# A hybrid decoder trunk on one core: the first copy of transposed probabilities on VectorE, a peak reduction later, and the first attention tile's first token half ahead of head 6

## The chip, the cores and the metric

The kernel runs on one core of a Trainium2 chip. The metric is the device time of one launch in microseconds, as the median of several runs. A core has TensorE (PE), VectorE (DVE), ScalarE (ACT), GpSimd (POOL) and SyncE (SP), each with its own stream of instructions worked through in the order in which it is written; they wait for each other by semaphores.

## The reference, cut to what matters

Two layers over 256 tokens of width 1024. The part that the change touches is the mixer of each layer:

```python
q, k, v, a, g = jnp.split(x @ w_in[l], cuts, axis=-1)
q = apply_rope(split_heads(q, B, S), cos, sin)
k = apply_rope(split_heads(k, B, S), cos, sin)
attn = moba_attention(q, k, split_heads(v, B, S))      # 8 heads of 64, causal
conv = conformer_conv(a, g, conv_w[l], ...)            # 512 channels
mixed = jnp.concatenate([attn, conv], axis=-1) @ w_out[l]
x = layer_norm(DEEPNORM_ALPHA * x + mixed, ln1_g[l], ln1_b[l])
ffn = peer_ffn(x, ...)
x = layer_norm(DEEPNORM_ALPHA * x + ffn, ln2_g[l], ln2_b[l])
```

With 256 tokens there is one block of keys, so attention is a causal softmax over at most 256 keys per head.

## The kernel before, in words

All weights come as a stream of tiles of 128 x 1024 float32 through a ring of four slots. The product of two float32 operands is made of three products of halves: ACT writes the high part of a tile (`head`, line 714), DVE the rest, raw minus high (`rest`, line 1168), and PE multiplies high by high, low by high and high by low (`tokens_by_tile`, lines 1956 to 1958; per token half of 128 that is six products of 512 columns for a tile). The tiles WO0 to WO0 + 7 are those of the output projection: WO0 to WO0 + 3 meet the four chunks of the convolution (`conv_project`), WO0 + 4 to WO0 + 7 the four pairs of heads (`last_tiles` with `attention_ready`). Every engine's order is written out by hand; nothing is rescheduled.

The attention of a layer goes head by head, and in pairs. On PE: `scores(pair)` (lines 2103, 2108); DVE finds the maxima of each row (`row_maxima`, line 1424); ACT makes the exponentials (`exps`, line 869), with their sums; DVE multiplies them by the reciprocal of the sum (`normalise`, lines 1433 to 1438, signal `pr_done`); PE transposes them into one PSUM bank, `pt_bank` (`probs_transposed`, line 2116, signal `pt_ps`); ACT copies that bank to `p_t` (line 857, signal `pt_done`). As there is one bank, the transposes of head g wait for `pt_done` of head g - 1. For a pair PE then makes the weighted values (`weighted_values`, lines 2130, 2132), ACT writes their high part (`pv_heads`, line 862) and DVE their rest (`pv_rests`, line 1444, signal `mix_lo`).

PE's order around the change: conv_project(0, 0); transposes of head 0; conv_project(0, 1); transposes of head 1; scores(1); conv_project(1, both); and so on. After head 5 come scores(3) and conv_project(3, both), then the transposes of head 6, weighted_values(2), the transposes of head 7, and `last_tiles`: for the first token half tile WO0 + 4, then weighted_values(3) and tile WO0 + 5, a small sum (`unit_sum(0)`), WO0 + 6 and WO0 + 7, then the second token half in two column halves. The signals `first_summed` and `half_summed` let DVE begin the layer norm (line 1276 is its sum with x). PE transposes the normed x and goes on with the tiles of the expert queries.

ACT's order around the change is this (`head(0, n)` is the high part of tile n):

```python
exps(1)
head(0, WO0 + 1)
probs_transposed(0)
conv_high(1)
probs_transposed(1)
...
probs_transposed(6)
pv_heads(2)
head(0, WO0 + 7)
probs_transposed(7)
```

Behind it follow a square of the first half-precision unit, pv_heads(3), a load of the activation table and the first half-precision tile (`half_head(0)`, line 724).

On DVE, `peak_of(0, ln1_g)` (line 1480) finds the largest absolute gain of the layer norm, `peak_of(1, ln1_b)` the largest shift. POOL waits for both (`peaks_found`, line 611) and makes powers of two from them in small steps (lines 612 to 617); DVE reads those at lines 1515 and 1518, behind `half_rest(0)` (line 1185), and POOL makes the scale of x from that, which ACT wants when it halves the normed x.

Of the kernel before, what the change touches and what calls it, by code (L numbers as in the profile page):

```python
# [29 lines left out]
P = 128  # L30
SEQ, D, DEPTH = 256, 1024, 2
HEADS, DH = 8, 64
# [13 lines left out]
CT = CW // P  # L46
PAIRS = HEADS // 2
HALF = D // 2
# [4 lines left out]
WO0 = QKV0 + 3 * (KC // 2)  # L53
# [4 lines left out]
RING = 4  # L58
# [115 lines left out]
def build(nc, x_in, stream, keys_t, conv_p, ln_p, rope, causal, x1_dram, out):  # L174
# [7 lines left out]
    with ctx:  # L182
# [73 lines left out]
        ln1_g, ln1_b = inside("ln1_g", 8192, [P, D]), inside("ln1_b", 12288, [P, D])  # L256
# [18 lines left out]
        p_t = inside("probs_t", 79872, [P, PROBS_RING, 3 * P])  # L275
# [59 lines left out]
        pt_bank, pv_bank = bank[4], bank[5]  # L335
# [29 lines left out]
        lo_done = [signal(f"lo_done{j}", TILES // RING) for j in range(RING)]  # L365
# [20 lines left out]
        pr_done, pt_ps = signal("probs_done", HEADS), signal("probs_t_ps", HEADS)  # L386
        pt_done, pv_ps = signal("probs_t_done", HEADS), signal("pv_ps", PAIRS)
        mix_hi, mix_lo = signal("mixed_hi", PAIRS), signal("mixed_lo", PAIRS)
# [308 lines left out]
        def _(act):  # L697
# [3 lines left out]
            for layer in range(DEPTH):  # L701
# [103 lines left out]
                for n in range(AG0, QKV0):  # L805
                    head(0, n + HI_LEAD)
                    c = (n - AG0) // 2
# [47 lines left out]
                def probs_transposed(g):  # L855
                    act.wait_ge(*pt_ps(layer, g + 1))
                    nc.scalar.activation(p_t[:, g % PROBS_RING, :], pt_bank[:, 0:3 * P], ACT.Copy)\
                      .then_inc(*pt_done.one)
# [48 lines left out]
                      .then_inc(*v_done.one)  # L907
                exps(1)
                head(0, WO0 + 1)
                probs_transposed(0)  # L910
                conv_high(1)
                probs_transposed(1)
                conv_high(2)
# [233 lines left out]
        def _(dve):  # L1147
            vec = nc.vector
# [12 lines left out]
            for layer in range(DEPTH):  # L1161
# [18 lines left out]
                def half_rest(f):  # L1180

                    n, slot = WQ0 + f, f // 2 % UNIT_SLOTS
                    dve.wait_ge(*hi_done(layer, n + 1))
                    here = half_parts(n)
                    vec.scalar_tensor_tensor(here[:, 1, :], raw_of(f), to_half[:, slot:slot + 1],  # L1185
                                             here[:, 0, :], ALU.mult, ALU.subtract)\
                       .then_inc(*lo_done[n % RING].one)
                    if f % 2 == 0 and 2 <= f // 2 + 1 < UNITS:
                        bound_of(f // 2 + 1)
                    if f // 2 + 2 == UNITS and f % 2:  # L1190
                        dve.wait_ge(*bound_made(layer, UNITS))
                        vec.tensor_reduce(w_unit[:, 2:3], bound[:, HC // 2:UNITS], X, ALU.max)\
                           .then_inc(*u_top.one)
# [196 lines left out]
                for m, count in enumerate(DVE_TAPS[0]):  # L1390
# [5 lines left out]
                    c = m // 2  # L1396
# [45 lines left out]
                def pv_rests(pair):  # L1442
                    dve.wait_ge(*mix_hi(layer, pair + 1))
                    vec.tensor_tensor(mixed[:, pair, 1, :], pv_bank[:, 0:SEQ],
                                      mixed[:, pair, 0, :].bitcast(f32), ALU.subtract)\
                       .then_inc(*mix_lo.one)
# [30 lines left out]
                def peak_of(n, table):  # L1477

                    dve.wait_ge(*ln1_in(layer, 2))
                    vec.tensor_reduce(x_peak[:, n:n + 1], table[:, :], X, ALU.max,  # L1480
                                      apply_absolute_value=True).then_inc(*peaks_found.one)
# [8 lines left out]
                    normalise(2 * pair + 1)  # L1490

                normalise(0)
                peak_of(0, ln1_g)
                normalise(1)
                rest(0, WO0 + 1)
                conv_rest(1)
# [13 lines left out]
                peak_of(1, ln1_b)  # L1510
                bound_of(0)
                pv_rests(PAIRS - 1)
                half_rest(0)
                dve.wait_ge(*w_made(layer, 1))
                vec.tensor_scalar(w_unit[:, 1:2].bitcast(u32), w_unit[:, 0:1].bitcast(u32),
# [321 lines left out]
        def _(pe):  # L1837
# [6 lines left out]
            for layer in range(DEPTH):  # L1844
# [103 lines left out]
                def tokens_by_tile(t, slot, stationary, chunks, banks, first, final):  # L1948

                    for n, (k, col, c) in enumerate(chunks):
                        dst, cols = banks[c][:, :], slice(col, col + HALF)
                        begin = first and n < len(banks)
                        end = final and n >= len(chunks) - len(banks)
                        mm(dst, stationary(0, t, k), hi[:, slot, cols], start=begin, stop=False)  # L1956
                        mm(dst, stationary(0, t, k), lo[:, slot, cols], start=False, stop=False)  # L1957
                        last = mm(dst, stationary(1, t, k), hi[:, slot, cols], start=False,  # L1958
                                  stop=end)
                    return last  # L1960
# [19 lines left out]
                def last_tiles(wait, stationary=None, behind_second=None):  # L1980


                    halves = [(0, 0, 0), (0, HALF, 1)]

                    def piece_of(t, j, chunks):

                        if stationary is None:
                            return half_tokens(t, j, [c for _, _, c in chunks], model_banks[t],
                                               j == 0, j == RING - 1)
                        return tokens_by_tile(  # L1990
                            t, j, lambda part, t, k: stationary(part, t, j), chunks,
                            model_banks[t], False, j == RING - 1)

                    for j in range(RING):
                        wait(j)
                        last = piece_of(0, j, halves)
                        if behind_second and j == 1:
                            behind_second()
                    last.then_inc(*first_summed.one)
                    for c in range(2):  # L2000
                        for j in range(RING):
                            last = piece_of(1, j, halves[c:c + 1])
                            if c == 1:
                                last.then_inc(*tile_used.one)
                            elif j == RING - 1:
                                last.then_inc(*half_summed.one)
# [4 lines left out]
                def mixed_part(part, t, k):  # L2011
                    return mixed[:, k, part, t * P:(t + 1) * P]

                model_banks = [[acc_banks[2 * t], acc_banks[2 * t + 1]] for t in range(TT)]
# [96 lines left out]
                def probs_transposed(g):  # L2111
                    pe.wait_ge(*pr_done(layer, g + 1))
                    if g >= 1:
                        pe.wait_ge(*pt_done(layer, g))
                    for c in range(3):
                        last = nc.tensor.transpose(pt_bank[:, c * P:(c + 1) * P],
                                                   pr[:, g % PROBS_RING, c * P:(c + 1) * P],
                                                   ident[:, :])
                    last.then_inc(*pt_ps.one)

                def weighted_values(pair):

                    if pair:
                        pe.wait_ge(*mix_lo(layer, pair))
                    for e in range(2):
                        g = 2 * pair + e
                        pe.wait_ge(*pt_done(layer, g + 1))
                        rows, cols = slice(DH * e, DH * e + DH), slice(g * DH, (g + 1) * DH)

                        mm(pv_bank[rows, 0:SEQ], v_sb[:, 0, cols],  # L2130
                           p_t[:, g % PROBS_RING, 0:2 * P], start=True, stop=False)
                        last = mm(pv_bank[rows, P:SEQ], v_sb[:, 1, cols],
                                  p_t[:, g % PROBS_RING, 2 * P:3 * P], start=False, stop=True)
                    last.then_inc(*pv_ps.one)

                def conv_project(c, t):
# [7 lines left out]
                    if t == TT - 1:  # L2144
                        last.then_inc(*tile_used.one)

                pe.wait_ge(*conv_out(layer, 2))
                pe.wait_ge(*acc_done(layer, 1))
                sums_of_chunks(0, acc)
# [14 lines left out]
                conv_project(0, 0)  # L2164
                pe.wait_ge(*v_done(layer, TT))
                for g in range(HEADS):
                    probs_transposed(g)
                    if g == 0:
                        conv_project(0, 1)
                    elif g % 2 == 0:  # L2170
                        weighted_values(g // 2 - 1)
                    elif g + 2 < HEADS:
                        scores(g // 2 + 1)
                        for t in range(TT):
                            conv_project(g // 2 + 1, t)


                def attention_ready(c):
                    n = WO0 + CT + c
                    if c == 1:  # L2180
                        weighted_values(PAIRS - 1)
                    pe.wait_ge(*mix_lo(layer, c + 1))
                    pe.wait_ge(*lo_done[n % RING](layer, n // RING + 1))

                last_tiles(attention_ready, lambda part, t, c: mixed_part(part, t, c),
                           lambda: unit_sum(0))
# [203 lines left out]
```

## Time and profile before

| | us |
|---|---|
| median of 3 runs | 1761.12 |
| lowest, highest | 1760.9, 1761.22 |
| profiled execution, whole time | 1761.4 |
| its span | 1759.4 |
| PE busy | 1745.8 (99%) |
| DVE busy | 1472.0 (84%) |
| ACT busy | 1323.9 (75%) |
| POOL busy | 458.0 (26%) |
| granted clock of PE, mean | 0.999 |

The profile is of one execution. Ends of PE's products are modelled and overlap the next start, so the distance between two starts, not the duration, is what a product takes; idle time that is given in brackets is what passed between the modelled end before and the start. In the page's chain of waits a step on the path that sets the end is put down to the engine that was at work in it. A DVE or ACT instruction has a measured start and end. The stretch of the change lies between 80 and 109 us in the first layer and again between 954 and 983 us in the second.

### The profile page before, as it was taken

What the parts mean: (1) busy time and instruction counts of PE and PEld (TensorE: products, weight loads), DVE (VectorE), ACT (ScalarE), POOL (GpSimd) and SP (SyncE); (2) the same over time, 40 slices, a digit from 0 to 9 for tenths busy, and PEclk for the clock granted to TensorE, in tenths of its full rate; (3) what the DMA queues carried; (4) which work ended last, traced back from release to release, by engine and by line L of the source; (5) the groups of instructions that cost most, each with busy time, mean ns of one, the idle gap of its engine ahead of it and who ended that gap; (6) DMA issues with size and microseconds to landing.
All of it is one profiled execution on the core that took longest, in us unless ns stands there. A gap on an engine that the chain in (4) does not pass through costs nothing.

```text
span 1759.4 us, 37807 instructions
## 1 busy us (share of the span) xinstructions
PE 1745.8 (99%) x14014; PEld 1371.3 (78%) x14014; DVE 1472.0 (84%) x2632; ACT 1323.9 (75%) x1773; POOL 458.0 (26%) x643
## 2 busy tenths in 40 slices
PE   8999999999999999999999999999999999999998
PEld 8779888899988888544487898888999888884443
DVE  8988989778878888787898799897877788877887
ACT  4689999888864445888746899998888644468885
POOL 0000011122224333555400100111222233335553
PEclk9999999999999999999999999999999999999999
DMA  7646565555545566666275556655555355757661
GB/s 256 209 156 213 195 202 193 191 188 181 184 131 175 178 238 229 228 203 203 87 223 181 177 196 203 203 192 193 184 180 184 133 178 167 261 205 239 203 204 37
DMA packets 96005, 333.52 MB, mean 190 GB/s; under 512 B 11680, under 2 KB 16032, under 8 KB 95648
## 3 DMA queue, kind: packets, MB, share of 16 engines
q1 hardware_dynamic: 88992, 317.51, 54.4%
q10 hardware_dynamic: 6912, 14.77, 2.7%
q8 instruction: 51, 0.84, 0.2%
q14 instruction: 50, 0.41, 0.1%
HBM read 328.20 MB, written 4.03 MB: 189 GB/s over the span
## 4 chain that ended last, share of the span: by engine, by line
PE 92%; DVE 5%; ACT 2%; DMA 1%; issue 0%; DVEq 0%; SPq 0%; ACTq 0%
PE bank L1889 14%; PE bank L1891 14%; PE bank L1890 14%; PE bank L1956 8%; PE bank L1958 8%; PE bank L1957 8%; PE bank L1972 6%; PE bank L1974 6%; PE bank L1976 6%; PE bank L2239 3%; DVE lo L1168 2%; DVE conv_acc L1344 1%; PE bank L2046 1%; PE bank L2197 1%; DMA raw<-in_stream 1%; ACT probs L869 0%
## 5 line engine op out<-in xcount | busy, mean ns | idle before, releaser
L1891 PE MATMUL bank<-xt_half,half_tiles 128*128 128x256 f16 x2272 | 619.3, 273 | 0.0
L1890 PE MATMUL bank<-xt_half,half_tiles 128*128 128x256 f16 x2272 | 619.1, 272 | 0.0
L1889 PE MATMUL bank<-xt_half,half_tiles 128*128 128x256 f16 x2272 | 619.0, 272 | 0.0
L1185 DVE SCALAR_TENSOR_TENSOR half_tiles<-raw,to_half,half_tiles 128x1024 f16<-128x1024 f32 x280 | 357.6, 1277 | 79.9 <-ACT half_tiles L724 78.5
L714 ACT ACTIVATE hi<-raw 128x1024 fp32r<-128x1024 f32 x184 | 194.5, 1060 | 235.2 <-PE bank L1958 195.2
L724 ACT ACTIVATE half_tiles<-raw,to_half 128x1024 f16<-128x1024 f32 x280 | 319.5, 1141 | 3.7 <-POOL to_half L606 3.4
L606 POOL TENSOR_SCALAR to_half<-unit_bound 128x1 int32<-128x1 int32 x144 | 59.4, 412 | 856.8 <-DVE unit_bound L1176 856.8
L732 ACT ACTIVATE squares_unread<-raw 128x2048 bf16<-128x2048 f32 x140 | 266.4, 1903 | 0.1
L1168 DVE TENSOR_TENSOR lo<-raw,hi 128x1024 fp32r<-128x1024 f32 x184 | 240.0, 1308 | 4.8 <-ACT hi L714 3.5
L1891 PEld LDWEIGHTS bank<-xt_half,half_tiles 128*128 128x128 f16 x2272 | 221.9, 98 | 26.1
L1889 PEld LDWEIGHTS bank<-xt_half,half_tiles 128*128 128x128 f16 x2272 | 222.0, 98 | 25.7
L1890 PEld LDWEIGHTS bank<-xt_half,half_tiles 128*128 128x128 f16 x2272 | 221.8, 98 | 24.0
L1956 PE MATMUL bank<-hi,w_split 128*128 128x512 f32 x512 | 203.4, 397 | 0.0
L1958 PE MATMUL bank<-hi,w_split 128*128 128x512 f32 x512 | 199.9, 390 | 0.0
L1957 PE MATMUL bank<-lo,w_split 128*128 128x512 f32 x512 | 199.3, 389 | 0.0
L658 POOL TENSOR_TENSOR w_split<-h,w_split 128x256 fp32r<-128x256 f32 x128 | 129.3, 1011 | 264.0 <-ACT w_split L1051 241.0
L1976 PE MATMUL bank<-half_tiles,w_half 128*128 128x512 f16 x512 | 194.1, 379 | 0.0
L1974 PE MATMUL bank<-half_tiles,w_half 128*128 128x512 f16 x512 | 194.1, 379 | 0.0
L1972 PE MATMUL bank<-half_tiles,w_half 128*128 128x512 f16 x512 | 194.1, 379 | 0.0
L996 ACT ACTIVATE h<-bank,from_half 128x256 f32<-128x256 f32 x256 | 119.7, 469 | 88.4 <-PE bank L1891 88.4
L1199 DVE SCALAR_TENSOR_TENSOR half_tiles<-v_raw,v_to_half,half_tiles 128x1024 f16<-128x1024 f32 x128 | 179.0, 1413 | 6.2 <-ACT half_tiles L1073 6.1
L1073 ACT ACTIVATE half_tiles<-v_raw,v_to_half 128x1024 f16<-128x1024 f32 x128 | 145.6, 1138 | 43.4 <-PE bank L1976 38.0
(259 smaller groups left out, 2761.6 us busy)
## 6 DMA issues: line engine op xcount, KB each, us to landing
raw<-in_stream SPq DMA_DIRECT2D x464, 512.0 KB, 3.7
v_raw<-in_stream SPq DMA_DIRECT2D x128, 512.0 KB, 4.2
early_raw<-in_stream SPq DMA_DIRECT2D x8, 512.0 KB, 4.7
shifted_u<-x_kept ACTq DMA_DIRECT2D x16, 142.0 KB, 5.2
ln_g<-in_ln_p ACTq DMA_DIRECT2D x4, 512.0 KB, 6.6
ln_b<-in_ln_p ACTq DMA_DIRECT2D x4, 512.0 KB, 9.0
keys_sb<-in_keys_t ACTq DMA_DIRECT2D x2, 1024.0 KB, 6.1
x_kept<-x ACTq DMA_DIRECT2D x4, 512.0 KB, 3.9
```

The source lines that it names most:

```text
L724: nc.scalar.activation(half_parts(n)[:, 0, :], raw_of(f), ACT.Copy, scale=to_half[:, slot_of(f)]).then_inc(*hi_done.one)
L1168: vec.tensor_tensor(lo[:, j, :], raw[:, j, :], hi[:, j, :].bitcast(f32), ALU.subtract).then_inc(*lo_done[j].one)
L1185: vec.scalar_tensor_tensor(here[:, 1, :], raw_of(f), to_half[:, slot:slot + 1], here[:, 0, :], ALU.mult, ALU.subtract)\
L1889: mm(dst, weight(0, slot, k), xt[:, k, 0, :], start=k == 0, stop=False)
L1890: mm(dst, weight(0, slot, k), xt[:, k, 1, :], start=False, stop=False)
L1891: last = mm(dst, weight(1, slot, k), xt[:, k, 0, :], start=False, stop=k == KC - 1)
L1956: mm(dst, stationary(0, t, k), hi[:, slot, cols], start=begin, stop=False)
L1957: mm(dst, stationary(0, t, k), lo[:, slot, cols], start=False, stop=False)
L1958: last = mm(dst, stationary(1, t, k), hi[:, slot, cols], start=False, stop=end)
L1972: mm(dst, w_half[:, slot, 0, tok], half_w[:, slot, 0, cols], start=first, stop=False)
L1974: mm(dst, w_half[:, slot, 0, tok], half_w[:, slot, 1, cols], start=False, stop=False)
L1976: last = mm(dst, w_half[:, slot, 1, tok], half_w[:, slot, 0, cols], start=False, stop=final)
```

## The change

ACT's copy of head 0's transposed probabilities is made by DVE, between `normalise(0)` and `normalise(1)`, where `peak_of(0, ln1_g)` stood; it waits for PE's transposes of head 0. `peak_of(0, ln1_g)` moves behind `pv_rests(PAIRS - 1)`, ahead of `half_rest(0)`. On PE, the six products of tile WO0 + 4 with the first token half come out of `last_tiles` and stand ahead of the transposes of head 6, with their waits (`attention_ready(0)`, which is only moved up in the text). For the layer's other use of `last_tiles`, without a `stationary`, nothing changes.

```diff
--- before.py
+++ after.py
@@ -907,7 +907,6 @@
                       .then_inc(*v_done.one)
                 exps(1)
                 head(0, WO0 + 1)
-                probs_transposed(0)
                 conv_high(1)
                 probs_transposed(1)
                 conv_high(2)
@@ -1490,7 +1489,8 @@
                     normalise(2 * pair + 1)
 
                 normalise(0)
-                peak_of(0, ln1_g)
+                dve.wait_ge(*pt_ps(layer, 1))
+                vec.tensor_copy(p_t[:, 0, :], pt_bank[:, 0:3 * P]).then_inc(*pt_done.one)
                 normalise(1)
                 rest(0, WO0 + 1)
                 conv_rest(1)
@@ -1510,6 +1510,7 @@
                 peak_of(1, ln1_b)
                 bound_of(0)
                 pv_rests(PAIRS - 1)
+                peak_of(0, ln1_g)
                 half_rest(0)
                 dve.wait_ge(*w_made(layer, 1))
                 vec.tensor_scalar(w_unit[:, 1:2].bitcast(u32), w_unit[:, 0:1].bitcast(u32),
@@ -1991,7 +1992,7 @@
                             t, j, lambda part, t, k: stationary(part, t, j), chunks,
                             model_banks[t], False, j == RING - 1)
 
-                    for j in range(RING):
+                    for j in range(0 if stationary is None else 1, RING):
                         wait(j)
                         last = piece_of(0, j, halves)
                         if behind_second and j == 1:
@@ -2143,6 +2144,13 @@
                                           model_banks[t], c == 0, False)
                     if t == TT - 1:
                         last.then_inc(*tile_used.one)
+
+                def attention_ready(c):
+                    n = WO0 + CT + c
+                    if c == 1:
+                        weighted_values(PAIRS - 1)
+                    pe.wait_ge(*mix_lo(layer, c + 1))
+                    pe.wait_ge(*lo_done[n % RING](layer, n // RING + 1))
 
                 pe.wait_ge(*conv_out(layer, 2))
                 pe.wait_ge(*acc_done(layer, 1))
@@ -2164,6 +2172,10 @@
                 conv_project(0, 0)
                 pe.wait_ge(*v_done(layer, TT))
                 for g in range(HEADS):
+                    if g == HEADS - 2:
+                        attention_ready(0)
+                        tokens_by_tile(0, (WO0 + CT) % RING, lambda part, t, k: mixed_part(part, t, 0),
+                                       [(0, 0, 0), (0, HALF, 1)], model_banks[0], False, False)
                     probs_transposed(g)
                     if g == 0:
                         conv_project(0, 1)
@@ -2174,13 +2186,6 @@
                         for t in range(TT):
                             conv_project(g // 2 + 1, t)
 
-
-                def attention_ready(c):
-                    n = WO0 + CT + c
-                    if c == 1:
-                        weighted_values(PAIRS - 1)
-                    pe.wait_ge(*mix_lo(layer, c + 1))
-                    pe.wait_ge(*lo_done[n % RING](layer, n // RING + 1))
 
                 last_tiles(attention_ready, lambda part, t, c: mixed_part(part, t, c),
                            lambda: unit_sum(0))
```

## Rows read from the trace of the kernel before

**Rows 1.** The page, part 4: shares of the chain that ended last, by engine.

```profile
PE 92%; DVE 5%; ACT 2%; DMA 1%; issue 0%; DVEq 0%; SPq 0%; ACTq 0%
```

**Rows 2.** Timeline of PE: start us, us, engine, line, operation, count [idle before <- releaser].

```profile
81.08 0.55 PE L2116 MATMUL bank<-ident,probs 128*128 128x128 f32 x3
...
82.61 0.40 PE L1958 MATMUL bank<-hi,mixed 128*128 128x512 f32 x1
83.30 0.52 PE L2116 MATMUL bank<-ident,probs 128*128 128x128 f32 x3 [0.29 <-ACT probs_t L857]
...
84.75 0.48 PE L1956 MATMUL bank<-hi,mixed 128*128 128x512 f32 x1
```

**Rows 3.** Timeline of ACT, the copy of head 0's transposed probabilities.

```profile
82.64 0.52 ACT L857 ACTIVATE probs_t<-bank 128x384 f32<-128x384 f32 x1
```

**Rows 4.** Timeline of DVE around heads 0 and 1, and at head 6.

```profile
80.75 1.21 DVE L1480 TENSOR_REDUCE x_peak<-ln_g 128x1 f32<-128x1024 f32 x1
81.88 0.15 DVE L1433 RECIPROCAL small<-small 128x2 f32<-128x2 f32 x1
...
82.81 1.22 DVE L1168 TENSOR_TENSOR lo<-raw,hi 128x1024 fp32r<-128x1024 f32 x1 [0.19 <-ACT hi L714]
83.95 0.42 DVE L1450 TENSOR_TENSOR mixed<-conv_squares,mixed 128x256 fp32r<-128x256 f32 x1
...
98.30 0.17 DVE L1433 RECIPROCAL small<-small 128x2 f32<-128x2 f32 x1 [0.25 <-ACT probs L869]
```

**Rows 5.** Groups of DVE by form: busy us, mean ns | idle before.

```profile
L1230 DVE COPY v_sums<-bank 128x512 f32<-128x512 f32 x8 | 5.1, 683 | 0.2
...
L1689 DVE CAST i_t<-bank 128x256 f16<-128x256 f32 x12 | 4.3, 415 | 0.0
```

**Rows 6.** Timeline of PE around heads 6 and 7.

```profile
98.40 0.39 PE L1957 MATMUL bank<-lo,mixed 128*128 128x512 f32 x1
98.63 0.39 PE L1958 MATMUL bank<-hi,mixed 128*128 128x512 f32 x1
99.11 0.55 PE L2116 MATMUL bank<-ident,probs 128*128 128x128 f32 x3
...
100.69 0.48 PE L1956 MATMUL bank<-hi,mixed 128*128 128x512 f32 x1
...
102.25 0.69 PE L2130 MATMUL bank<-probs_t,v 128*64 128x256 f32 x4
```

**Rows 7.** Timeline of ACT around heads 6 and 7.

```profile
99.69 0.49 ACT L857 ACTIVATE probs_t<-bank 128x384 f32<-128x384 f32 x1 [0.62 <-PE bank L2116]
100.52 0.38 ACT L862 ACTIVATE mixed<-bank 128x256 fp32r<-128x256 f32 x1 [0.34 <-PE bank L2132]
100.80 1.05 ACT L714 ACTIVATE hi<-raw 128x1024 fp32r<-128x1024 f32 x1
...
101.75 0.48 ACT L857 ACTIVATE probs_t<-bank 128x384 f32<-128x384 f32 x1
```

**Rows 8.** Timelines of ACT and DVE between pairs 0 and 2.

```profile
88.95 0.38 ACT L862 ACTIVATE mixed<-bank 128x256 fp32r<-128x256 f32 x1 [0.34 <-PE bank L2132]
...
92.44 0.17 DVE L1433 RECIPROCAL small<-small 128x2 f32<-128x2 f32 x1 [0.41 <-ACT probs L869]
```

**Rows 9.** Timeline of DVE ahead of the layer norm.

```profile
106.89 1.28 DVE L1185 SCALAR_TENSOR_TENSOR first_half_tile<-early_raw,to_half,first_half_tile 128x1024 f16<-128x1024 f32 x1 [1.59 <-ACT first_half_tile L724]
...
108.16 0.14 DVE L1518 TENSOR_SCALAR x_peak<-x_peak 128x1 uint32<-128x1 uint32 x1
108.22 0.68 DVE L1276 SCALAR_TENSOR_TENSOR residual<-x,bank 128x512 f32<-128x512 f32 x1
```

**Rows 10.** Timeline of POOL (GpSimd), end of the chain on the peaks.

```profile
106.09 0.22 POOL L617 TENSOR_SCALAR x_peak<-x_peak 128x1 f32<-128x1 f32 x1
```

**Rows 11.** Timeline of PE in the second layer, head 1.

```profile
957.59 0.52 PE L2116 MATMUL bank<-ident,probs 128*128 128x128 f32 x3 [0.28 <-ACT probs_t L857]
```

**Rows 12.** Windows: stretch, length, busy PE PEld DVE ACT POOL, granted clock, DMA.

```profile
1752.60:1755.20 2.60, 0.00 (x0) 0.00 (x0) 2.50 (x6) 1.41 (x3) 0.00 (x0) 1.00 0.54 202
```

## The prediction

> **What bounds the kernel now.** The chain of waits comes first: TensorE (PE) carries 92% of the span, VectorE (DVE) 5% and ScalarE (ACT) 2% [rows 1]. Work moved between DVE and ACT is therefore worth something only where one of them holds PE. The change sits in one stretch that occurs once per layer, the attention heads and the projection around them, so I then read the timelines of PE, ACT and DVE side by side from 80 to 109 us. PE has two places there at which it is held.
>
> The first is at 83.30 us. The transposes of head 1 sat idle for 0.29 us and were released by ACT's copy of head 0's transposed probabilities [rows 2]. That copy began at 82.64, behind ACT's high part of a weight tile, and lasted 0.52 [rows 3]. PE's last product before it started at 82.61, and products of this kind follow each other by 0.23 us (98.40, 98.63), so its slot ended at 82.84. PE lost 83.30 - 82.84 = 0.46 us [rows 2, 6].
>
> The second is head 6. The last conv product ends its slot at 98.63 + 0.23 = 98.86, and the transposes of head 6 start at 99.11: 0.25 us lost to DVE's normalised probabilities. Behind them the first half of the attention tile (six products from 100.69) lies between the transposes of head 7 and the values product of the last pair, which starts at 102.25 [rows 6]. What ACT does meanwhile matters most: copy of head 6 at 99.69, high part of the values at 100.52, high part of a weight tile at 100.80 (1.05 us), and only then the copy of head 7 at 101.75, lasting 0.48 and so ending at 102.23 [rows 7]. The last values product starts 0.02 later. It is held by ACT, not by PE's own work: from the transposes of head 6 it is 102.25 - 99.11 = 3.14 us, whatever PE does in between, as long as that fits.
>
> **The change, part by part: the copy on DVE.** ACT loses one copy, and DVE gets one of 128x384 from PSUM. The nearest rows are the DVE copy of 128x512 with 683 ns and the cast of 128x256 with 415 ns [rows 5]; halfway is 0.55 us, which I take, with these two as ends. The transposes of head 0 start at 81.08 and need 0.55 us [rows 2], so the copy runs from 81.65. The peak reduction that stood here (80.75 to 81.96) is gone; before, normalising head 1 began at 81.88 [rows 4]. DVE starts an instruction some 0.08 before the last one's recorded end (peak at 80.75 + 1.21 against 81.88), so normalising now begins at 81.65 + 0.55 - 0.08 = 82.12, which is 0.24 later. On PE, 0.81 us lie between that reciprocal and the transposes (98.30 to 99.11 in the same pattern of head 6) [rows 4, 6]: 82.93 against 83.30, a gain of 0.37.
>
> Who is late next? The conv projection that started at 84.75 [rows 2] also needs DVE's low part and conv rest. Queued behind the DVE copy are normalising head 1 (0.67 us to the next start, to 82.79) and then the low part, which started at 82.81 after waiting for ACT, so it isn't delayed. The conv rest after it still starts at 83.95 and ends at 84.37 [rows 4]. PE without that would be there at 84.38, so it starts at about 84.42: the gain that passes on is 84.75 - 84.42 = **0.33 us**. A copy of 0.42 us gives the same, since the conv rest then decides; one of 0.68 delays it by about 0.11 and leaves 0.22.
>
> Does it last until head 6? PE is packed from 84.75 until the first values product is made. ACT takes the first values at 88.95 only when PE has made them, and runs without a break to the exponentials of the second next pair. DVE waited for those at 92.44 (idle 0.41) [rows 8], and PE waits for DVE. Each link starts from PE's earlier time, so I carry 0.33 through; conv_project(3) ends its last slot at 98.53.
>
> **The peak of the gain, later on DVE.** 1.21 us move to between the last values' rest and the first half-precision rest. DVE stood idle there for 1.59 us, waiting for ACT's first half tile [rows 9]. It fits, with 0.4 to spare, and costs nothing. Were that cover gone, it would cost up to 1.2 us. On GpSimd the peaks are wanted by a chain that had been done at 106.09 + 0.22, while DVE read it behind the half rest, at 108.16, just ahead of the sum at 108.22 [rows 9, 10]. It starts from the second peak, now the one moved. It ends about 1.2 us later relative to the rest, still some 0.6 before it is read.
>
> **The attention tile ahead of head 6.** Its six products take 6 x 0.23 = 1.38 us; its values are long there and DVE makes its low part ahead of the maxima of heads 6 and 7, so by the order of the code neither wait can hold. No DMA and no queue entry moves; SP waits on later counts of the same tile, raised after its second half as before. But PE's transposes of head 6 are now behind it: 98.53 + 1.38 = 99.91 instead of 99.11, **0.80 us later** (1.38, less the 0.25 wait it fills and the 0.33 won earlier; with the slow copy 1.38 - 0.25 - 0.22 = 0.91). DVE's probabilities are no longer late.
>
> Behind it, the 3.14 us to the last values product repeat, since copy, values, weight tile and copy stay in ACT's order. PE has less to put beside them: where the piece was, from 100.69 to 102.25, it now stands idle, 1.56 us from slot to slot and some 0.3 less in the profile, whose modelled ends reach beyond the slots. So the values product starts at 99.91 + 3.14 = 103.05 against 102.25: later by 0.80. Everything after shifts by it. ACT's squares and first half tile follow the same copy; DVE starts the layer norm's sums at 108.22 behind them [rows 9]; PE runs gapless from there to the norm. Nothing is won back: the piece was free where it stood, in ACT's shadow.
>
> The order on PE is the heart of this. At 83.30 PE stood still for a copy, although the scores behind it wanted nothing from it [rows 2]. The Trainium skill (TensorE: Matmul & The Clock Gate, "Step-by-step: what each phase is for") says the same: only weight loads are pulled ahead, "The MATMULs themselves stay in program order". By its opposite, products overtaking a waiting one, neither move would change PE and the sum would be only the first gain, below zero.
>
> **Sum.** The second layer shows the same pattern (idle 0.28 at 957.59) [rows 11]. So 2 x (1.38 - 0.25 - 0.33) = +1.6 us. The profiled execution has a span of 1759.4 and took 1761.4 us in all, 0.3 above the median of 1761.12; I apply the difference to the median: **1762.7 us**, +0.09%. A measurement of this kernel tells about 0.2% (3.5 us) from no change, so it comes out as none.
>
> **Rivals.**
> A. *The tile ahead is a gain.* If the last values product were held by PE's work and not by ACT's copy, moving the piece would merely fill the 0.25 us, and the two parts would give 2 x (-0.33 - 0.25) = -1.2 us: 1760.0. Even a partial version (late gap absorbed before the norm) ends near 1760.5. For it: PE is the bound of the kernel nearly everywhere. Against: the copy ends 0.02 us before the product starts. 6%.
> B. *The copy wins nothing.* If DVE's copy or its wait costs more than 0.9 us, or the 0.33 is lost on the way to head 6 to a link of ACT or DVE that doesn't move, the piece costs its full 1.38 - 0.25 = 1.13 per layer: 1763.4. 11%.
> C. *The new gap lowers the clock, slower by more than 0.2%.* Place: PE idle for 1.3 us before the last values product, twice. Once the granted clock falls to its lower level, 1.2 GHz, products take twice as long. For the 18 products that follow for the first half of the tokens, 4.1 us at 0.23 each, that is 4.1 more per layer: 1762.7 + 8.2 = 1770.9. It decides once the gap is long enough to bring the clock down. Against: the granted clock was still 1.00 over a 2.6 us stretch without any product at the end [rows 12]. The Trainium skill (TensorE: Matmul & The Clock Gate, "Why this matters for your kernels") warns of idle gaps between bursts of matmuls for this reason; the trace shows no fall at a gap of this size. With a fall the time would be 1770.9. 3%.
> D. *The peak, or its chain on GpSimd, isn't covered.* Then the norm starts up to 1.2 later per layer: 1765.1 at worst, over the bound for a change. 3%.
>
> **Numbers.** Forecast with its bounds (0.76 to 0.91 per layer is 1762.6 to 1762.9, and half a microsecond each way for stages further down): 77%. The range 1761.3 to 1763.8 holds forecast and B, and leaves out A, C and D. Faster by over 0.2% needs -3.5 us, for which I find no mechanism: 2%. Slower by over 0.2%: C, D and what I overlook, 6%. Within 0.2%: 92%.
>
> **What would show it.** Right: PE's 0.29 idle at head 1 gone or below 0.1; a DVE copy of 0.5 to 0.6 us; head 6's transposes 0.8 later, without a wait; a new PE wait of about 1.3 us for ACT's copy of head 7, in both layers; the later peak inside DVE's idle time; the norm's first sum 0.8 later. Wrong: no such wait (A); the first conv projection where it was (B); PEclk below 1 after the gap (C); the half rest started by its own engine (D).

## The result and the profile after

The changed kernel takes 1763.44 us (median of 22 runs, 1762.38 to 1764.13) against 1761.11 us for the kernel before (22 runs, 1760.39 to 1761.61). The ratio is 1.0013, 95% interval 1.0007 to 1.0019: slower by 2.3 us, or 0.13%, where +1.6 us was forecast. The profiled execution has a span of 1761.8 us, 2.4 more than before.

The two traces start some tenths of a microsecond apart, so places are best told from one common event. The table counts from the start of the transposes of head 0, in the first layer, and is worked out from the starts in the two timelines. The second layer is within 0.06 us of it.

| us from the transposes of head 0 | before | after | difference |
|---|---|---|---|
| transposes of head 1 | 2.22 | 1.86 | -0.36 |
| transposes of head 6 | 18.03 | 18.86 | +0.83 |
| first product behind the last values product | 22.00 | 22.77 | +0.77 |
| DVE's first half rest | 25.81 | 26.59 | +0.78 |
| first sum of the layer norm | 27.14 | 28.33 | +1.19 |
| PE's transposes of the normed x | 31.85 | 32.94 | +1.09 |

Down to the half rest the forecast of 0.80 per layer is met within 0.03. Another 0.41 arises between the half rest and the norm's first sum, where the prediction had nothing. The last row tells how much of it reaches PE, which bounds the kernel. Before, PE came to these transposes with product behind product and waited for nothing; now it waits for DVE's normed x:

```profile
112.93 1.12 PE L1858 MATMUL bank<-ident,x 128*128 128x128 f32 x8
```

```profile
113.94 1.23 PE L1859 MATMUL bank<-ident,x 128*128 128x128 f32 x8 [0.21 <-DVE x L1297]
```

The first line is of the kernel before, the second of the changed one. So 0.1 of the 0.41 is taken up by the time that the normed x used to lie ready, and 0.3 remains. The two layers together, 1.09 and 1.16 us, make 2.25 of the 2.3 us.

The shares of the chain that ended last, which answer to [rows 1], are little changed:

```profile
PE 95%; DVE 4%; ACT 1%; issue 0%; POOL 0%; DVEq 0%; POOLq 0%; ACTq 0%
```

GpSimd (POOL) is named now, where it wasn't, but its share is 0%, and it is named as well in a kernel below in which nobody waits for it at the norm (after_peak_in_gap). The early part, from the timelines of PE and DVE of the changed kernel (start us, us, engine, line, operation, count [idle before <- releaser]):

```profile
82.54 0.40 PE L1959 MATMUL bank<-hi,mixed 128*128 128x512 f32 x1
82.86 0.55 PE L2117 MATMUL bank<-ident,probs 128*128 128x128 f32 x3
...
84.35 0.50 PE L1957 MATMUL bank<-hi,mixed 128*128 128x512 f32 x1
```

```profile
81.58 0.56 DVE L1493 COPY probs_t<-bank 128x384 f32<-128x384 f32 x1 [0.83 <-PE bank L2117]
82.06 0.16 DVE L1432 RECIPROCAL small<-small 128x2 f32<-128x2 f32 x1
...
82.73 1.23 DVE L1167 TENSOR_TENSOR lo<-raw,hi 128x1024 fp32r<-128x1024 f32 x1
83.87 0.42 DVE L1449 TENSOR_TENSOR mixed<-conv_squares,mixed 128x256 fp32r<-128x256 f32 x1
```

The wait of 0.29 us in [rows 2] is gone, and the copy lasts 0.56 us. DVE's low part waits for nothing now and follows at once, and PE starts the conv projection 84.35 - 81.00 = 3.35 us after head 0 where it took 84.75 - 81.08 = 3.67.

The late part on PE and ACT, which answers to [rows 6, 7]:

```profile
99.86 0.49 PE L2117 MATMUL bank<-ident,probs 128*128 128x128 f32 x3
...
101.09 0.55 PE L2117 MATMUL bank<-ident,probs 128*128 128x128 f32 x3
102.11 0.65 PE L2131 MATMUL bank<-probs_t,v 128*64 128x256 f32 x2 [0.47 <-DVE mixed L1443]
102.59 0.38 PE L2133 MATMUL bank<-probs_t,v 128*64 128x128 f32 x2
102.98 0.65 PE L2131 MATMUL bank<-probs_t,v 128*64 128x256 f32 x2
103.46 0.38 PE L2133 MATMUL bank<-probs_t,v 128*64 128x128 f32 x2
103.77 0.50 PE L1957 MATMUL bank<-hi,mixed 128*128 128x512 f32 x1
```

```profile
100.39 0.49 ACT L857 ACTIVATE probs_t<-bank 128x384 f32<-128x384 f32 x1 [1.68 <-PE bank L2117]
101.22 0.38 ACT L862 ACTIVATE mixed<-bank 128x256 fp32r<-128x256 f32 x1 [0.34 <-PE bank L2133]
101.50 1.05 ACT L714 ACTIVATE hi<-raw 128x1024 fp32r<-128x1024 f32 x1
...
102.44 0.48 ACT L857 ACTIVATE probs_t<-bank 128x384 f32<-128x384 f32 x1
```

ACT stands idle for 1.68 us instead of 0.62, because the transposes that it waits for are behind the tile. Its copy of head 7 ends at 102.44 + 0.48 = 102.92, and the second half of the last values product starts at 102.98.

Then the timelines of DVE and GpSimd (POOL) between the last values and the layer norm, which answer to [rows 9, 10]:

```profile
105.89 1.21 DVE L1479 TENSOR_REDUCE x_peak<-ln_g 128x1 f32<-128x1024 f32 x1
107.59 1.28 DVE L1184 SCALAR_TENSOR_TENSOR first_half_tile<-early_raw,to_half,first_half_tile 128x1024 f16<-128x1024 f32 x1 [0.49 <-ACT first_half_tile L724]
108.79 0.15 DVE L1516 TENSOR_SCALAR w_unit<-w_unit 128x1 uint32<-128x1 uint32 x1
109.26 0.15 DVE L1519 TENSOR_SCALAR x_peak<-x_peak 128x1 uint32<-128x1 uint32 x1 [0.33 <-POOL x_peak L617]
109.33 0.68 DVE L1275 SCALAR_TENSOR_TENSOR residual<-x,bank 128x512 f32<-128x512 f32 x1
```

```profile
107.20 0.29 POOL L612 TENSOR_SCALAR w_unit<-x_peak 128x1 f32<-128x1 f32 x1 [1.28 <-DVE x_peak L1479]
107.60 1.32 POOL L614 TENSOR_SCALAR x_peak<-x_peak 128x1 f32<-128x1 f32 x1
109.01 0.22 POOL L617 TENSOR_SCALAR x_peak<-x_peak 128x1 f32<-128x1 f32 x1
```

DVE's first half rest (line 1184) runs from 107.59 to 108.87. GpSimd's step on one number per partition starts 0.01 us after it and lasts 1.32 us instead of the 0.26 that it took before:

```profile
105.74 0.26 POOL L614 TENSOR_SCALAR x_peak<-x_peak 128x1 f32<-128x1 f32 x1
```

GpSimd's steps end at 109.23, and DVE, which reads them ahead of the norm's first sum, has waited 0.33 us. In the list of the chain that ended last, in order of time (start us, us, engine, tile, line), the step stands on the path, in both layers (here the first). In the kernel before the path runs over PE's products at that time.

```profile
107.60 1.33 POOL x_peak L614
```

### The profile page after: what moved, and what is told of

It reads as the page before. It is cut to its first block, busy times and chain, and to the rows that moved or that the text cites. A ratio compares the mean times of both kernels' runs of the same rounds, so it can differ in the third digit from the quotient of the medians.

```text
span 1761.8 us, 37807 instructions
## 1 busy us (share of the span) xinstructions
PE 1748.1 (99%) x14014; PEld 1372.2 (78%) x14014; DVE 1474.2 (84%) x2634; ACT 1323.5 (75%) x1771; POOL 458.5 (26%) x643
## 4 chain that ended last, share of the span: by engine, by line
PE 95%; DVE 4%; ACT 1%; issue 0%; POOL 0%; DVEq 0%; POOLq 0%; ACTq 0%
PE bank L1890 15%; PE bank L1892 14%; PE bank L1891 14%; PE bank L1957 8%; PE bank L1959 8%; PE bank L1958 8%; PE bank L1973 6%; PE bank L1977 6%; PE bank L1975 6%; PE bank L2244 3%; PE bank L2047 1%; PE bank L2202 1%; DVE lo L1167 1%; DVE conv_acc L1343 1%; DVE x L1297 0%; PE bank L2104 0%
```

## The experiments

Three theories were put up for the surplus of 0.7 us. Theory 1: the copy on DVE wins some 0.3 us per layer, the tile ahead costs 1.13, and the late peak costs 0.4, since GpSimd's step is held up by DVE's half rest. Theory 2: the surplus over the forecast comes from the tile, whose values product now runs in two pieces. Theory 3: the copy wins nothing, and the tile costs the whole of it (rival B of the prediction, whose price of 1763.4 happens to be what was measured). Each kernel ran 11 times, against 21 or 33 runs of the kernel before on the same chip; the last four columns are places counted from the transposes of head 0 in the first layer, as above (18.03, 25.81, 27.14 and 31.85 before). "Sum" is the norm's first sum, "normed x" PE's transposes of the normed x.

| kernel | median | before | difference | ratio, 95% interval | head 6 | half rest | sum | normed x |
|---|---|---|---|---|---|---|---|---|
| tile_only | 1763.39 | 1761.34 | +2.05 | 1.0003 to 1.0021 | 19.15 | 26.87 | 28.20 | 32.89 |
| peak_late | 1762.11 | 1761.34 | +0.77 | 0.9996 to 1.0014 | 18.03 | 25.82 | 27.56 | 32.17 |
| copy_peak_late | 1761.50 | 1761.34 | +0.16 | 0.9992 to 1.0010 | 17.76 | 25.54 | 27.29 | 31.90 |
| after_peak_in_gap | 1762.85 | 1761.34 | +1.51 | 1.0000 to 1.0018 | 18.80 | 26.52 | 27.85 | 32.57 |
| after_read_later | 1762.67 | 1761.31 | +1.36 | 0.9998 to 1.0016 | 18.80 | 26.53 | 27.73 | 32.55 |
| copy_peak_read_later | 1760.66 | 1761.31 | -0.65 | 0.9987 to 1.0005 | 17.74 | 25.52 | 26.72 | 31.54 |
| after_act_swapped | 1763.69 | 1761.31 | +2.38 | 1.0003 to 1.0021 | 18.84 | 26.75 | 28.22 | 32.82 |
| read_later | 1761.33 | 1761.31 | +0.02 | 0.9990 to 1.0008 | 18.05 | 25.84 | 27.04 | 31.84 |
| peak_late_read_first | 1762.45 | 1761.33 | +1.12 | 0.9997 to 1.0015 | 18.03 | 26.51 | 27.70 | 32.32 |
| copy_peak_read_later_2 | 1760.62 | 1761.33 | -0.71 | 0.9987 to 1.0005 | 17.75 | 25.53 | 26.73 | 31.53 |

Half a microsecond is small against these intervals of 0.0009 (1.6 us) either way. What decides is that the places in the traces, which agree between the two layers within about 0.1 us, give the same differences: twice the shift of the last column is the difference of the medians within 0.2 us in every row but after_act_swapped, where it is 1.9 against 2.4; the profiled execution of that kernel was itself 0.7 below its median.

**tile_only.** The tile ahead of head 6, with ACT's copy and the early peak put back.

```diff
 # against the changed kernel
@@ ACT
                 head(0, WO0 + 1)
+                probs_transposed(0)
                 conv_high(1)
@@ DVE
                 normalise(0)
-                dve.wait_ge(*pt_ps(layer, 1))
-                vec.tensor_copy(p_t[:, 0, :], pt_bank[:, 0:3 * P]).then_inc(*pt_done.one)
+                peak_of(0, ln1_g)
                 normalise(1)
...
                 pv_rests(PAIRS - 1)
-                peak_of(0, ln1_g)
                 half_rest(0)
```

> The tile's first token half ahead of head 6 and nothing else: ACT copies head 0 again, the peak of the gain stands early again. Theory 1 (my steps, plus a GpSimd instruction held up by DVE for the late peak): the six products cost 6 x 0.23 = 1.38 us less the 0.25 us wait that they fill, 1.13 per layer, +2.3 us, 1763.4; GpSimd's step on the peak is back to 0.26 us. Theory 2 (the surplus over the forecast comes from the tile: the values product of the last pair now runs in two pieces): 1.13 + 0.4 per layer, +3.1 us. Theory 3 (the copy wins nothing, the tile costs 1.13 in full and makes all of the change): +2.3 us as well.

+2.05 us. Head 6 is at 19.15 - 18.03 = 1.12 later, as six products less the wait come to, the half rest 1.06, the sum 1.06 and the normed x 1.04. No further 0.4 appears, so theory 2 falls. Theories 1 and 3 are not told apart by this one.

**peak_late.** Only `peak_of(0, ln1_g)` moved, from between `normalise(0)` and `normalise(1)` to between `pv_rests(PAIRS - 1)` and `half_rest(0)`.

```diff
                 normalise(0)
-                peak_of(0, ln1_g)
                 normalise(1)
...
                 pv_rests(PAIRS - 1)
+                peak_of(0, ln1_g)
                 half_rest(0)
```

> The peak of the gain late and nothing else. Theory 1: GpSimd's second step on the peaks starts as DVE's first half rest does and lasts 1.3 us instead of 0.26; DVE waits some 0.3 to 0.4 us for the third, and the layer norm starts 0.4 later in both layers: +0.8 us. Theories 2 and 3, and the working of the prediction: the peak lies in DVE's idle time, 0.

+0.77 us. Up to the half rest nothing has moved (25.82 against 25.81); behind it the sum is 0.42 late, and the normed x 0.32, since PE now waits 0.20 us for it. The timelines of GpSimd and of DVE:

```profile
106.22 0.29 POOL L612 TENSOR_SCALAR w_unit<-x_peak 128x1 f32<-128x1 f32 x1 [1.28 <-DVE x_peak L1480]
106.62 1.32 POOL L614 TENSOR_SCALAR x_peak<-x_peak 128x1 f32<-128x1 f32 x1
108.03 0.22 POOL L617 TENSOR_SCALAR x_peak<-x_peak 128x1 f32<-128x1 f32 x1
```

```profile
106.61 1.28 DVE L1185 SCALAR_TENSOR_TENSOR first_half_tile<-early_raw,to_half,first_half_tile 128x1024 f16<-128x1024 f32 x1 [0.48 <-ACT first_half_tile L724]
107.81 0.15 DVE L1515 TENSOR_SCALAR w_unit<-w_unit 128x1 uint32<-128x1 uint32 x1
108.28 0.15 DVE L1518 TENSOR_SCALAR x_peak<-x_peak 128x1 uint32<-128x1 uint32 x1 [0.33 <-POOL x_peak L617]
```

The reduction itself is covered: the half rest is still started by ACT, with 0.48 us to spare. It's the chain behind the peak that costs.

**copy_peak_late.** The copy on DVE and the late peak, PE as before.

```diff
@@ ACT
                 head(0, WO0 + 1)
-                probs_transposed(0)
                 conv_high(1)
@@ DVE
                 normalise(0)
-                peak_of(0, ln1_g)
+                dve.wait_ge(*pt_ps(layer, 1))
+                vec.tensor_copy(p_t[:, 0, :], pt_bank[:, 0:3 * P]).then_inc(*pt_done.one)
                 normalise(1)
...
                 pv_rests(PAIRS - 1)
+                peak_of(0, ln1_g)
                 half_rest(0)
```

> Copy on DVE and late peak, with the tile where it stood before. Theory 1: -0.33 for the copy and +0.4 for the peak in each layer, +0.1 us in all, no change that can be told. Theory 2: -0.7 us. Theory 3: 0.

+0.16 us. Against peak_late, head 6 is 0.27 earlier (17.76), the half rest 0.28 and the sum 0.27; the medians differ by 1762.11 - 1761.50 = 0.61. The copy wins 0.3 us per layer, which reaches the norm and PE's transposes behind it in full (31.90 against 32.17). Theory 3 falls: its total was right by coincidence. The three parts add up to 2.05 + 0.77 - 0.61 = +2.2 us, against +2.3 for the whole change.

**after_peak_in_gap.** The changed kernel, with the peak in DVE's new idle time.

```diff
                 rest(0, WO0 + 5)
+                peak_of(0, ln1_g)
                 pv_rests(2)
...
                 pv_rests(PAIRS - 1)
-                peak_of(0, ln1_g)
                 half_rest(0)
```

> The changed kernel with the peak of the gain moved into the 1.00 us in which DVE now waits for the values of the third pair. Theory 1: GpSimd's steps run right behind the peak of the shift, ahead of the half rest, at 0.2 to 0.3 us each; DVE doesn't wait for them; the norm starts 0.4 earlier than in the changed kernel: -0.8 us against it, 1762.6, the forecast. Theories 2 and 3: as the changed kernel, 1763.4.

+1.51 us over the kernel before, 0.8 less than the change. DVE's timeline has the reduction at 100.11 and no wait behind the half rest:

```profile
100.11 1.21 DVE L1479 TENSOR_REDUCE x_peak<-ln_g 128x1 f32<-128x1024 f32 x1
101.24 0.41 DVE L1443 TENSOR_TENSOR mixed<-bank,mixed 128x256 fp32r<-128x256 f32 x1
...
107.11 1.28 DVE L1184 SCALAR_TENSOR_TENSOR first_half_tile<-early_raw,to_half,first_half_tile 128x1024 f16<-128x1024 f32 x1 [1.60 <-ACT first_half_tile L724]
108.32 0.14 DVE L1516 TENSOR_SCALAR w_unit<-w_unit 128x1 uint32<-128x1 uint32 x1
108.38 0.14 DVE L1519 TENSOR_SCALAR x_peak<-x_peak 128x1 uint32<-128x1 uint32 x1
108.44 0.68 DVE L1275 SCALAR_TENSOR_TENSOR residual<-x,bank 128x512 f32<-128x512 f32 x1
```

With the chain covered, as the prediction took it to be, the change comes out 0.1 us from the forecast of +1.6.

**after_read_later.** The changed kernel, where DVE reads the chain and makes the two powers behind its first two sums.

```diff
+                def powers():
+
                     dve.wait_ge(*w_made(layer, 1))
...
-                layer_norm(0, ln1_g, ln1_b, x1_ready)
+                layer_norm(0, ln1_g, ln1_b, x1_ready, powers)
@@ layer_norm, which takes a fifth argument, between=None
                     summed(0, 1)
+                    if between:
+                        between()
                     centred_gain(0)
```

> The changed kernel, in which DVE reads GpSimd's steps (and makes the two powers) behind its two first sums of the layer norm instead of ahead of them. Theory 1: GpSimd's second step is still held for 1.3 us, but nobody waits for it; the norm's first sum starts behind the half rest, 0.5 us earlier than in the changed kernel, and with the two powers of 0.13 us now behind it the gain is 0.4 per layer: -0.8 us against the changed kernel, 1762.6. If the surplus isn't from that wait: as the changed kernel, 1763.4.

+1.36 us, 1.0 below the change. GpSimd's step still lasts 1.31 us (107.53), but the sum follows the half rest by 27.73 - 26.53 = 1.20 us, with no wait.

**read_later.** The same edit, `powers` behind `summed(0, 1)`, on the kernel before, as control.

> The kernel before with the powers read later and nothing else, as the control for the two kernels with that edit. GpSimd's steps are done long before in both, so the two powers of 0.13 us only change places: 0 us, at most 0.1 either way. If the edit wins something by itself, that has to come off the others.

+0.02 us: the edit alone wins nothing that reaches the end.

**copy_peak_read_later**, run twice. The copy on DVE, the late peak, and the powers read later, with PE as before: the diffs of copy_peak_late and after_read_later together.

> Copy on DVE, late peak, powers read later, and the tile where it stood before: what is left of the change once its two costs are taken out. Theory 1: -0.33 per layer, -0.7 us, 1760.4, below both kernels. If the copy wins nothing: 1761.1.

> The kernel with copy on DVE, late peak and powers read later a second time, to narrow its interval: 1760.4 to 1760.7, 0.7 us below the kernel before. If that first gap was drift between the runs: no gap.

-0.65 and -0.71 us, lower than both kernels. Each interval still holds 1, so by time alone it isn't shown. The trace has the norm's first sum at 26.72 and 26.73 instead of 27.14. Of these 0.42 us some 0.12 are the two powers, which now run behind the sum; the transposes of the normed x come at 31.54 instead of 31.85, 0.31 earlier, and twice that is about the gap of the medians.

**after_act_swapped.** The changed kernel with ACT's last two steps before its square exchanged.

```diff
                 pv_heads(2)
-                head(0, WO0 + 7)
                 probs_transposed(7)
+                head(0, WO0 + 7)
```

> The changed kernel with ACT's copy of head 7 ahead of the high part of tile WO0 + 7. It tests that ACT's order holds the last values product. Theory 1: the product's second half starts some 0.7 us earlier (about 102.3 instead of 103.0) and PE's idle time there falls; but ACT does the same work before its square and its first half tile, so the layer norm starts no earlier, and the time hardly moves, 0 to -0.3 us against the changed kernel. Rival (PE's work up to the norm sets the end): -0.7 per layer, -1.4 us.

+2.38 us, as the change. On PE it does what it should (timeline):

```profile
100.41 0.55 PE L2117 MATMUL bank<-ident,probs 128*128 128x128 f32 x3
101.43 0.75 PE L2131 MATMUL bank<-probs_t,v 128*64 128x256 f32 x4 [0.48 <-DVE mixed L1443]
```

From the transposes of head 7 the values product is done in one piece from 1.02 us on, where its second half came 1.89 us behind in the changed kernel. So ACT's order held it. But of the 0.78 us that PE has won at the product behind (22.77 - 21.99) it loses 0.60 again a tile later, where its small sum waits for ACT's square:

```profile
104.37 0.18 PE L1882 MATMUL bank<-unit_squares,bound_sums 128*128 128x1 bf16 x1 [0.37 <-ACT squares_unread L732]
```

That square began at 102.33 - 80.34 = 21.99 us from head 0 instead of 102.81 - 81.00 = 21.81, and the half rest at 26.75 instead of 26.59. So ACT holds PE in one place or the other. What is left doesn't show in the time: in this kernel, as in the changed one, PE's transposes wait for a norm that GpSimd's chain delays, and they come only 0.12 us earlier. The same swap with that chain covered was not run. By an estimate from these rows, its sum would stand 1.33 us behind the half rest as before the change, at 28.08, and the normed x 4.61 behind that as in peak_late, at 32.69, where after_peak_in_gap has 32.57: nothing won, since ACT also sets the half rest.

The same run shows GpSimd's hold in another place. The half rest (107.09 to 108.37) now starts later against the chain, so the second step ends as the half rest begins, and the third is caught:

```profile
106.84 0.27 POOL L614 TENSOR_SCALAR x_peak<-x_peak 128x1 f32<-128x1 f32 x1
107.20 1.25 POOL L617 TENSOR_SCALAR x_peak<-x_peak 128x1 f32<-128x1 f32 x1
```

**peak_late_read_first.** The kernel before with the peak late, where DVE waits for the chain ahead of its half rest, so that nothing runs beside it.

```diff
                 peak_of(0, ln1_g)
-                half_rest(0)
                 dve.wait_ge(*w_made(layer, 1))
...
                                   EXPONENT, None, ALU.bitwise_and).then_inc(*x_power.one)
+                half_rest(0)
```

> The kernel with only the peak late, in which DVE waits for GpSimd's steps and makes the powers ahead of its first half rest, so that no half rest runs beside them. It tells whether DVE's instruction holds GpSimd's, or whether the late place alone makes that step slow. Held by the half rest: the second step lasts 0.26 to 0.29 us again, at the same place behind the peak; the half rest starts 0.7 us later than with the peak late alone, the norm's first sum 0.5 later than in the kernel before, +1.1 us. Another cause, such as a first step after a long rest of GpSimd: the second step stays at 1.3 us, the half rest starts 1.7 later, and the time is over +3 us.

+1.12 us. GpSimd's timeline:

```profile
105.75 0.29 POOL L612 TENSOR_SCALAR w_unit<-x_peak 128x1 f32<-128x1 f32 x1 [1.28 <-DVE x_peak L1480]
106.16 0.27 POOL L614 TENSOR_SCALAR x_peak<-x_peak 128x1 f32<-128x1 f32 x1
106.51 0.22 POOL L617 TENSOR_SCALAR x_peak<-x_peak 128x1 f32<-128x1 f32 x1
107.00 1.15 POOL L620 TENSOR_SCALAR x_peak<-x_peak 128x1 int32<-128x1 int32 x1 [0.28 <-DVE x_peak L1517]
```

The second step is back to 0.27 us at the same distance from the peak; the one that runs beside the half rest is now the fourth, 1.15 us instead of 0.19. DVE's line:

```profile
106.83 1.28 DVE L1185 SCALAR_TENSOR_TENSOR first_half_tile<-early_raw,to_half,first_half_tile 128x1024 f16<-128x1024 f32 x1
```

So it's DVE's instruction that holds GpSimd's, whichever step that is.

## Why the prediction was right, and where it was not

Right in direction and range: +1.6 was forecast, +2.3 measured, inside 1761.3 to 1763.8. That the range held is in part luck. The forecast's own bounds, with half a microsecond for stages further down, end at 1763.4, just below the 1763.44 measured; the range reached further to take in rival B, whose mechanism didn't occur. The prediction also held that a difference below 0.2% can't be told from none; with 22 runs on each side the interval is 0.06% either way, and slower is clear of 1. Step by step:

- **The copy.** 0.55 us taken, 0.56 measured; head 1 earlier by 0.37 forecast, 0.36 measured. The gain that passes on, 0.33, is 0.32 at the conv projection (3.35 against 3.67) and 0.27 to 0.29 at head 6; where the last 0.03 to 0.05 go stays open. DVE's conv rest was close behind, as said: it ended at 84.29, 0.06 before the product.
- **The tile ahead.** 1.38 - 0.25 = 1.13 forecast, 1.12 in tile_only; with the copy, head 6 was 0.80 later by forecast and 0.83 in the trace. The last product group is 0.77 later, by 0.80 forecast. "The piece was free where it stood, in ACT's shadow" is borne out by after_act_swapped, in which the values product came 0.9 us earlier once ACT's copy did, and most of that was lost again to ACT's square. The form of the new wait was forecast less well: not one of 1.3 us for ACT's copy of head 7, but 0.47 for DVE's rest of the third values in front of the first half, and the copy in front of the second.
- **The failed step is the late peak's chain.** "It ends about 1.2 us later relative to the rest, still some 0.6 before it is read." The three steps of GpSimd were summed with their durations of before (0.29, 0.26, 0.22), when DVE stood idle beside them. In their new place the second runs beside the half rest and takes 1.32. The chain ended 0.33 us too late instead of 0.6 in time, and the norm started 0.4 later. Of that 0.3 reached PE in each layer (peak_late: 0.32, +0.77 us in all), and that is the surplus over the forecast. This was the second half of rival D, to which 3% had been given, at about a third of its worst price; its sign, a half rest started by its own engine, didn't appear, since ACT still started it.
- Rival B had the measured number for a wrong reason, which only copy_peak_late told. Rival A is refuted by tile_only. C didn't occur: the granted clock was 0.999 as before, and 1.00 in the stretches from 101.0 to 103.2 and from 102 to 104 us, around the new waits.

## What to carry to other kernels

Work that is ahead of a handover to another engine isn't free, even for an engine that has an idle 0.25 us there: the piece hid 1.38 us in the shadow of ACT's chain and, moved up, put most of that in front of the chain. When an instruction is moved into idle time, follow what reads its result to the end, and price each short step by what will run beside it in the new place, not by its duration in the old one. And count a delay where it reaches the engine that bounds the kernel: 0.4 us at the norm's first sum were 0.3 at PE's next wait. A total that fits is no proof of a mechanism; leaving out one part at a time is.

## What the runs showed of the hardware

A GpSimd instruction on 128x1 elements takes 0.19 to 0.29 us alone, and 1.15 to 1.33 us where it starts during a DVE `scalar_tensor_tensor` of 128x1024 with two operands in SBUF (the half rest of 1.28 us): it ends 0.04 to 0.08 us after that instruction. Seven kernels show this, for three different steps. Beside the norm's sum, which has x in SBUF and the other operand in PSUM, nothing is held. One kernel, after_read_later, shows the contrast. Its third step begins within the norm's first sum and takes 0.22 us. The steps at lines 623 and 626 run beside the two products with the gain (128x512, both operands in SBUF) and take 0.76 and 0.57 us instead of 0.22 and 0.21, the second ending 0.08 after that pair:

```profile
108.71 0.68 DVE L1275 SCALAR_TENSOR_TENSOR residual<-x,bank 128x512 f32<-128x512 f32 x1
...
110.29 1.41 DVE L1287 SCALAR_TENSOR_TENSOR x<-residual,small,ln_g 128x512 f32<-128x512 f32 x2
```

```profile
108.93 0.22 POOL L617 TENSOR_SCALAR x_peak<-x_peak 128x1 f32<-128x1 f32 x1
110.22 0.19 POOL L620 TENSOR_SCALAR x_peak<-x_peak 128x1 int32<-128x1 int32 x1 [1.07 <-DVE x_peak L1523]
110.37 0.76 POOL L623 TENSOR_SCALAR x_peak<-x_peak 128x1 f32<-128x1 f32 x1
111.21 0.57 POOL L626 TENSOR_SCALAR x_peak<-x_peak 128x1 f32<-128x1 int32 x1
```

The Trainium skill (SBUF — State Buffer, "SBUF: two separate sides") says that a DVE instruction with two SBUF inputs and a GpSimd instruction that reads SBUF exclude each other for a whole instruction, the first to start having the ports. The rows agree where DVE starts first, down to the 0.01 us by which the half rest of the changed kernel came ahead. No row shows DVE held: the step at 110.22 began 0.07 us before DVE's pair and ended 0.12 into it, and the pair took 1.41 us, no more than the 1.42 of the kernel before.

The values product of one head takes PE as long as that of two: 102.98 to 103.77, 0.79 us for four products, against 102.25 to 103.08, 0.83 us for eight, when both heads are ready (0.90 in after_act_swapped). The two heads write different halves of the bank's partitions, and only together do they seem to share the time; no run was made to test why. Here it cost nothing, as the first half ran in idle time.
